# One hybrid-mixer and mixture-of-experts layer in float32: values of mixer A projected tile by tile, the last routing and the last expert pair rearranged

## The diff under test

Mixer A's values (groups 4 and 5) are projected per tile, between the norms and transposes of the tiles, and its queries and keys after that. The third chunk of w_in is loaded after the second tile of x, the transposed rows take w_in in plain row order, and the first norm writes without a permutation. The last tile is transposed and routed in halves. The gain of the second norm is applied on DVE before the scale is known, and the scale on ACT. Routing products go to the score banks with counters of their own. The places of the first two pairs are found before those of the others. For the last two pairs the gate weights are loaded and multiplied before the up weights, and the last down weights arrive as column halves in other ring slots. The last pair's rows aren't scattered: they are multiplied by a matrix `choiceT` (slot to token, with the weights) into eight banks; the other rows are read back after pair 14's scatter. The final row scaling is all on DVE. Cut to its core:

```diff
-    for i in range(NT + 1):
-        plan += [("ln1", i)] if i < NT else []
-        plan += [("hT", i - 1)] if i else []
-        plan += [("table",)] if i == 1 else []
-    plan += project(A, range(6))
+    plan = [("table",), ("ln1", 0), ("ln1", 1), ("hT", 0)]
+    for i in range(NT):
+        values = project(A, (4 + i // 2,))[i % 2 * KC // 2:(i % 2 + 1) * KC // 2]
+        plan += values[0:2]
+        plan += [("ln1", i + 2)] if i + 2 < NT else []
+        plan += [("hT", i + 1)] if i + 1 < NT else []
+        plan += values[2:]
+    plan += project(A, range(4))
...
-    plan += [("h2T", last), ("slot", last - 1), ("norm2", last), ("route", last), ("pick", last), ("rank", last),
-             ("slot", last), ("slots",), ("count",), ("weights", last - 1), ("weights", last)]
+    plan += [("slot", last - 1, 0), ("route", last, 0), ("h2T", last, 1), ("ln2", last), ("route", last, 1),
+             ("gain", last), ("norm2", last), ("pick", last), ("rank", last),
+             ("slot", last, 0), ("slots", 0), ("slot", last, 1), ("slots", 1), ("count",),
+             ("weights", last - 1), ("weights", last)]
...
-    win_d = w_in[0].rearrange("(p c) n -> p c n", c=KC)
+    win_d = w_in[0].rearrange("(c p) n -> p c n", p=P)
...                                                                        # SP
+                if i == 1:
+                    load_in(2)
+            for g in (0, 1, *range(3, 12)):
+                load_in(g)
...
+            def gate_then_up(q):
+                b0 = 2 * (q % 2)
+                sp.wait_ge(s_gu, q - 1)
+                for z in range(2):
+                    load_gate_up(sp, 2 * q + z, b0 + z, (0,))
+                for z in range(2):
+                    dst, src = expert_chunks(2 * q + z, b0 + z)[1]
+                    sp.dma_start(dst, src).then_inc(s_uplast[b0 + z], 16)
...
+            gate_then_up(PAIRS - 2)
+            pair_down(last_it - 1, 1)
+            pair_down(last_it, 0)
+            gate_then_up(PAIRS - 1)
+            sp.wait_ge(s_gu, PAIRS - 1)
+            for half in range(2):
+                for z in range(2):
+                    src = expert_chunks(E - 2 + z, 0)[2][1]
+                    cols = slice(half * 512, (half + 1) * 512)
+                    sp.dma_start(lastdown[z][:, :, cols], src[:, :, cols]).then_inc(s_dnlast[half], 16)
+            sp.wait_ge(s_down, PAIRS - 2)
+            sp.wait_ge(s_yst[0], 16 * (PAIRS // 2))
+            sp.wait_ge(s_yst[1], 16 * (PAIRS // 2 - 1))
+            for i, k in read_order:
+                r0 = k * S + i * P
+                sp.dma_start(ybuf[i][:, k, :], y_d[r0:r0 + P, :]).then_inc(s_yg[2 * i + k], 16)
...                                                                        # ACT
+                elif kind == "norm2":
+                    act.wait_ge(s_gain, 2 * i + 2)
+                    act.wait_ge(s_rs2, i + 1)
+                    act.activation(hrow[:, i % 2, :], hrow[:, i % 2, :], ACT.Copy, scale=rs[:, 1, i:i + 1]).then_inc(s_h2, 1)
...                                                                        # PE
+            gate_then_up(PAIRS - 1)
             turn_hidden(last_it, 1)
-            down_products(last_it, 1)
+            down_products(last_it, 1, final=True)
+            for i, half in last_order:
+                o = bank[last_bank[(i, half)]]
+                cols = slice(half * 512, (half + 1) * 512)
+                if i == NT - 1:
+                    for k in range(2):
+                        pe.wait_ge(s_yg[2 * i + k], 16)
+                        pe.matmul(o[:], diagonal[:, k, :], ybuf[i][:, k, cols], start=(k == 0), stop=False)
+                pe.wait_ge(s_ylast, half + 1)
+                pe.matmul(o[:], choiceT[:, i, :], yrow[:, 1, cols],
+                          start=(i < NT - 1), stop=True).then_inc(s_comb, 1)
...                                                                        # DVE
+            for n, (i, k) in enumerate(read_order[0:2 * (NT - 1)]):
+                dve.wait_ge(s_yg[2 * i + k], 16)
+                dve.scalar_tensor_tensor(out=x2[:, i, :], in0=ybuf[i][:, k, :], scalar=comb[:, i, k:k + 1],
+                                         in1=x2[:, i, :], op0=ALU.mult, op1=ALU.add).then_inc(s_sum, 1)
+            def chosen(i):
+                for half in range(2):
+                    dve.wait_ge(s_comb, last_order.index((i, half)) + 1)
+                    half_row = x2[:, i, half * 512:(half + 1) * 512]
+                    dve.tensor_tensor(half_row, bank[last_bank[(i, half)]][:], half_row, ALU.add).then_inc(s_fin, 1)
```

More of the change, by code:

```diff
@@ L101, in plan_front @@
                 if i:
-                    plan.append(("h2T", i - 1))
+                    plan += [("h2T", i - 1, 0), ("h2T", i - 1, 1)]
+                if i >= 2:
+                    plan.append(("weights", i - 2))
                 between = half(0)[2:]
@@ L318, in hybrid_layer @@
         s_sum, s_sq3, s_orow, s_out = map(sem, ("s_sum", "s_sq3", "s_orow", "s_out"))
+        s_uplast = [sem(f"s_uplast{b}") for b in range(4)]
+        s_dnlast = [sem(f"s_dnlast{h}") for h in range(2)]
+        s_gatelast, s_choice, s_choiceT, s_chosen = map(sem, ("s_gatelast", "s_choice", "s_choiceT", "s_chosen"))
+        s_dhalf, s_ylast, s_comb, s_fin = map(sem, ("s_dhalf", "s_ylast", "s_comb", "s_fin"))
         def landed(eng, item, n=1):
@@ L385, in _ @@
                     sp.dma_start(lnb[:], ln1.to_broadcast([P, D])).then_inc(s_ln1b, 16)
[L387 to L391, removed]
+                if i == 1:
+                    load_in(2)
+            for g in (0, 1, *range(3, 12)):
+                load_in(g)
+                if g == 1:
                     landed(sp, ("table",), 2)
@@ L490, in _ @@
                     sp.wait_ge(s_dacc, 2 * NT * E)
-            for j in range(2):
-                sp.wait_ge(s_yst[j], 16 * (PAIRS // 2))
             for i in range(NT):
[L495 to L503, removed]
+                sp.wait_ge(s_orow, i + 1)
+                sp.dma_start(out[0, i * P:(i + 1) * P, :], orow[i]).then_inc(s_out, 16)
             sp.wait_ge(s_out, 16 * NT)
@@ L565, in _ @@
             pool.wait_ge(s_xzero, 1)
-            pool.wait_ge(s_idx, 1)
             for i in range(NT):
                 pool.wait_ge(s_h2out[i], 16)
+            pool.wait_ge(s_idx, 1)
             gather(0)
             gather(1)
+            pool.wait_ge(s_idx, 2)
             pool.wait_ge(s_dest, 1)
             pool.wait_ge(s_yzero, 16)
-            for pair in range(PAIRS + 1):
+            for pair in range(PAIRS):
                 if pair + 2 < PAIRS:
@@ L733, in _ @@
             pair_steps(last_it, 0)
[L734 to L749, removed]
+            rows_out(last_it, 0)
+            act.wait_ge(s_choiceT, 1)
+            act.activation(pt[:, 1, :], tbank[0][:], ACT.Copy).then_inc(s_chosen, 1)
+            act.wait_ge(s_gatelast, 1)
+            act.activation(gate_act[:, 1, :], sbank[1][:, 0:FE], ACT.Silu).then_inc(s_silu, 1)
+            act.wait_ge(s_yst[1], 16 * last_it)
+            act.wait_ge(s_dhalf, 1)
+            act.activation(yrow[:, 1, 0:512], obank[0][:], ACT.Copy).then_inc(s_ylast, 1)
+            act.wait_ge(s_down, PAIRS)
+            act.activation(yrow[:, 1, 512:1024], obank[1][:], ACT.Copy).then_inc(s_ylast, 1)
+            with act.If(crowded):
+                for n in range(2 * NT):
+                    i, z = divmod(n, 2)
+                    act.wait_ge(s_dturn, n + 1)
+                    act.activation(denseT[:, 4 * z:4 * z + 4, i * P:(i + 1) * P],
+                                   tbank[z][:].rearrange("p (c t) -> p c t", c=4), ACT.Copy).then_inc(s_dhT, 1)
+                with act.Fori(0, E, 1) as e:
+                    for a in range(FT):
+                        act.wait_ge(s_dgu, FT * e + (a + 1))
+                        act.activation(dense_act[:, a, :], pbank[0][:], ACT.Silu).then_inc(s_dsilu, 1)
+                act.wait_ge(s_dacc, 2 * NT * E)
             for i in range(NT):
-                act.wait_ge(s_sum, 2 * i + 2)
+                act.wait_ge(s_fin, 2 * i + 2)
                 if i:
@@ L772, in open_t, with open_r @@
                 return tbank[k % 2]
+            def open_r(k):
+                if k >= 2:
+                    pe.wait_ge(s_rempty, k - 1)
+                else:
+                    pe.wait_ge(s_biased, len(parts) - 1 + (k + len(parts)) % 2)
+                return sbank[k % 2]
             def turn8(item, src):
@@ L934, in _ @@
                                          start=(z == 0), stop=(z == min(i, NT - 1)))
-                    last.then_inc(s_pfull, 1)
+                    last.then_inc(s_rfull, 1)
                 elif kind == "slot":
-                    i = item[1]
-                    o = open_p(P_AT[item])
-                    pe.wait_ge(s_spread, i + 1)
-                    for q in range(PAIRS):
+                    i, z = item[1:]
+                    o = open_r(R_AT[item])
+                    pe.wait_ge(s_spread, i + 1 + z)
```

(171 more changed lines are left out.)

227 lines of the change are left out of this document (129 added, 98 removed).

## What the kernel has to compute

```python
h  = rmsnorm(x, ln1)
proj = h @ w_in                       # 1024 x 3076: q, k, v of four mixers A, B, C, F and a forget gate
o  = [dilated(A), differential(B), moba(C), forgetting(F)]   # 4 heads of 64 each, causal
x  = x + concat(o) @ w_out            # w_out 1024 x 1024
h2 = rmsnorm(x, ln2)
# 4 groups of 8 experts: the best group, and in it the best 2 experts, with softmax weights
out = 0
for e in range(32):
    hid = silu(h2 @ w_gate[e]) * (h2 @ w_up[e])       # 1024 x 256 each
    out = out + combine[:, e:e+1] * (hid @ w_down[e]) # 256 x 1024
return rmsnorm(x + out, ln_f)
```

## Baseline

| what | value |
|---|---|
| median of three runs | 665.77 us |
| the profiled execution | 665.52 us, span 663.7 us |
| PE busy | 558.3 us (84%) |
| DVE, ACT, POOL busy | 206.1, 141.0, 62.7 us |
| HBM read, written | 139.31 MB, 16.81 MB |
| chain that ended last | PE 69%, DMA 18%, DVE 5%, issue 3%, POOL 2% |
| transfers ring<-in_w_down, gate, up | 32, 30, 30 of 1024 KB |

### One profiled run, no edit

The page is one execution under the profiler, slowest core; times in us unless marked ns, Lnnn a source line. Parts: engine busy times, 40 slices in busy tenths (PEclk is TensorE's granted clock), DMA queues, the critical chain, the costliest instruction groups (busy, mean ns, idle before and its releaser), DMA issues.

```text
span 663.7 us, 7103 instructions
## 1 busy us (share of the span) xinstructions
PE 558.3 (84%) x2536; PEld 283.2 (43%) x2536; DVE 206.1 (31%) x628; ACT 141.0 (21%) x355; POOL 62.7 (9%) x86
## 2 busy tenths in 40 slices
PE   3899999999999999999999569997878787888710
PEld 2447446644666655545555425432223222223200
DVE  3110333345555452425556812110010101000137
ACT  4200222323333440313310112111010101011013
POOL 3000000000000000000000211111010111110116
PEclk9999999999999999999998669999797979888965
DMA  9998190100025000701100868999999999999564
GB/s 305 304 317 300 64 307 10 63 1 0 1 71 246 1 1 0 278 9 64 64 1 32 348 235 314 413 419 417 417 417 416 417 409 418 417 414 389 205 230 192
DMA packets 48046, 148.14 MB, mean 223 GB/s; under 512 B 9186, under 2 KB 21474, under 8 KB 39824
## 3 DMA queue, kind: packets, MB, share of 16 engines
q1 hardware_dynamic: 39048, 138.99, 54.1%
q0 software_dynamic: 4608, 8.40, 3.3%
q10 hardware_dynamic: 4360, 0.36, 0.6%
HBM read 139.31 MB, written 16.81 MB: 235 GB/s over the span
## 4 chain that ended last, share of the span: by engine, by line
PE 69%; DMA 18%; DVE 5%; issue 3%; POOL 2%; SPq 1%; ACT 1%; POOLq 0%; DVEq 0%
PE bank_P L808 17%; PE bank_S L986 14%; DMA ring<-in_w_up_dram 13%; PE bank_P L908 8%; PE bank_P L819 6%; PE bank_S L850 4%; PE bank_T L865 3%; PE bank_P L812 2%; PE bank_O L885 2%; PE bank_O L1012 2%; PE bank_P L1012 2%; DMA h_scratch<-hrow 2%; PE bank_P L829 1%; DVE hrow L1107 1%; PE bank_T L952 1%
## 5 line engine op out<-in xcount | busy, mean ns | idle before, releaser
L986 PE MATMUL bank_S<-ring,gb 128*64 128x512 f32 x480 | 121.4, 664 | 37.8 <-DMA ring<-in_w_up_dram 20.4
L808 PE MATMUL bank_P<-hT,ring 128*128 128x512 f32 x256 | 122.0, 610 | 0.7 <-ACT hT L607 0.7
L986 PEld LDWEIGHTS bank_S<-ring,gb 128*64 128x64 f32 x480 | 38.7, 152 | 118.9 <-issue 118.9
L808 PEld LDWEIGHTS bank_P<-hT,ring 128*128 128x128 f32 x256 | 45.6, 194 | 48.4 <-issue 45.8
L655 ACT ACTIVATE sc<-sc,negmax 128x128 f32<-128x128 f32 (+3 forms) x80 | 44.3, 555 | 100.3 <-DVE negmax L1233 100.3
L908 PE MATMUL bank_P<-ring,xo 128*128 128x512 f32 x128 | 60.8, 611 | 1.4 <-DVE hT L1282 1.4
L1233 DVE CUSTOM_DVE_ANT_0 sc<-bank_S,gb 128x128 f32<-128x128 f32 (+3 forms) x80 | 36.4, 489 | 71.4 <-PE bank_S L850 36.5
L1374 DVE COPY sc<-bank_S 128x256 f32<-128x256 f32 x16 | 6.8, 424 | 148.0 <-PE bank_S L994 148.0
L819 PE MATMUL bank_P<-ring,hT 128*128 128x256 f32 x192 | 45.5, 383 | 0.0
L607 ACT ACTIVATE pt<-bank_T 128x128 f32<-128x128 f32 (+3 forms) x64 | 27.3, 430 | 74.2 <-PE bank_T L865 73.8
L819 PEld LDWEIGHTS bank_P<-ring,hT 128*128 128x128 f32 x192 | 35.0, 190 | 9.5 <-issue 5.6
(11 more groups left out here) (163 smaller groups left out, 527.0 us busy)
## 6 DMA issues: line engine op xcount, KB each, us to landing
ring<-in_w_down_dram SPq DMA_DIRECT2D x32, 1024.0 KB, 22.4
ring<-in_w_gate_dram SPq DMA_DIRECT2D x30, 1024.0 KB, 14.3
ring<-in_w_up_dram SPq DMA_DIRECT2D x30, 1024.0 KB, 19.1
ring<-in_w_in_dram SPq DMA_DIRECT2D x11, 1024.0 KB, 13.9
ring<-in_w_out_dram SPq DMA_DIRECT2D x4, 1024.0 KB, 8.0
y_scratch<-junk SPq DMA_DIRECT2D x1, 4096.0 KB, 16.9
ring<-y_scratch SPq DMA_DIRECT2D x8, 512.0 KB, 7.5
gb<-table_scratch SPq DMA_DIRECT2D x3, 1024.0 KB, 6.1
```

Source lines behind the costliest of these rows:

```text
L808: last = pe.matmul(o[:], w[:, step, (g % 2) * P:(g % 2 + 1) * P], hT[:, step, :], start=(step == 0), stop=(step == KC - 1))
L986: last = pe.matmul(half_of(sbank[j], z), x_of(c), gate_up(b)[:, c, :, :], start=(c == 0), stop=(c == KC - 1))
```

## Forecast, written ahead of the run

It took PE's products, then the last routing and row store, then expert-stage transfers and a serial tail as bounds. Its terms gave 665.8 - 11 (front) - 1 (routing) - 16 (tail) = 638 us, range 629 to 648.

## On the chip

The kernel now needs 2.3% less time.

The changed kernel took 649.68 us (median of four runs, 649.57 to 649.85) against 665.08 us for the kernel before (median of four). The ratio is 0.9767, with a 95% interval of 0.9745 to 0.979. The profiled execution's span is 647.8 us, where it was 663.7 us.

The account below looks back on a forecast made before the run.

Parts of the forecast that it names:

- Bounds of the kernel: Whole kernel: PE's products to about 365 us, last routing and row store, transfers at about 417 GB/s until some 615 us, serial tail.
- Front, 11 us forecast: Start: mixer A's values (13.81 us of PE) move into the first 23.6 us, 3.5 us stay behind; about 11 us leave the path.
- Routing, 1 us gained by the forecast: Last routing: faster indices and a row store issued 1 to 2 us sooner, still behind 5 MB of weights, give about 1 us.
- The last down product 8 us sooner: Tail: the last down product comes some 8 us sooner, as only two half down products remain behind the last weights.
- Behind the last down product, about 20 us: Tail: twelve products of 0.86 us, an addition, a norm and a store give about 20 us, against 30.9 us before.
- the read-back's price: Tail: 4 MB of read-back, about 10 us, start after pair 14's scatter, probably set the new end and cost back part.
- 12 us ahead of the last pairs: Before the last expert pairs: the front's 11 us and the routing's 1 us of gain taken together.
- 16 us for the tail: Tail: net gain of about 16 us from the sooner last down product and shorter end, with part cost back by the read-back.

## Afterwards

### Why the prediction was wrong: 638 us forecast, 649.7 measured

**What made the kernel faster.** The main cause is at the end. The last expert pair's rows no longer go to memory and back, and pair 14 is finished early enough for the read-back to run beside pair 15. From the last down product to the end it took 20.4 us instead of 30.9. Taking both back (rows scattered, old order of the last weights) the kernel took 657.5 us instead of 649.7, so the two bring 7.8 us together, and only together: with the old order put back alone it took 657.0 us, with the scatter put back alone 658.2 us (1.7 us of that are one product that ran in part at the lower clock). The second cause is the front: with the old front alone it took 655.1 us, 5.4 us more. These two make 13.2 of the 15.4 us. The rest, about 2 us, is what is left of a larger gain, since the new routing cost 1.3 to 1.9 us. I put the gain to the final scaling without POOL: with the scatter back and that scaling kept, the tail was 27.7 us (28.4 us with the old order of the weights too) against 30.9 before. The traces support it: before, the one of eight sums that ran beside a POOL multiplication took 3.25 us and the others about 1.3; with no multiplication all took about 1.3. No run isolated it.

**Bounds of the kernel: right.** PE set the pace up to the last output product, the transfers in the expert stage (417 GB/s in the slices, after as before), then a serial tail. The front's gain passed through the transfer-bound stage, since that stage's start moved with it: the first gathered rows reached PE 4.85 us sooner and the gate products of pair 13 began 4.9 us sooner.

**Front, 11 us forecast: mis-sized, 5.4 to 6.0 measured.** The forecast moved mixer A's values, 13.8 us of PE, into the time of the norms and left 3.5 us of them behind. The mechanism was right, since these products left the path behind the norms. (The forecast's own terms give 10.3 us and not 11.) The failed step was to take the first 23.6 us as mostly waiting. Between 12.13 and 23.61 us PE was busy for 8.07 of 11.48 us, and the first 12 us can hold no value product, because the first transposes end only then. The queries and keys therefore began 10.2 us later (33.85 against 23.61 us) and themselves took 27.47 instead of 29.86 us. The balance is 13.81 - 10.24 + 2.39 = 6.0 us at the end of the first projections. The 2.39 us were no overlap: the slow first products are now those of the values, which took 15.88 instead of 13.81 us. Why the first ones are slow the traces don't tell, since the granted clock is 1.00 over both stretches (14.78 to 18.56 us now, 23.61 to 26.00 us before). By what PE did from its first transposes on, 2.6 of the 6.0 us were idle time that was filled. The four transposes took 5.2 instead of 7.9 us, the bias table's product of 2.3 us moved ahead of them, and the projections took 0.3 us less. But the first transposes start 2.0 us later, behind the bias table (12.13 instead of 10.16 us). I had looked at waits of the tiles and not at the idle time that PE really had.

**Routing, 1 us gained by the forecast, 1.3 to 1.9 us lost.** The mechanism was right, the sign was not. I said that faster indices would give almost nothing, since the gather waits for a store behind 5 MB of expert weights. The indices came 9.3 us sooner, and the store was issued 1.9 us sooner relative to the last output product; yet it took 12.17 instead of 10.33 us to land. In both kernels it landed some 17 us after the first of the 5 MB of loads was issued (at 364.34 us before, 359.65 us now), so an earlier issue behind them gained nothing. With the old front, so with this part's effect by itself, the last output product ended 1.3 us later and the first rows reached PE 1.9 us later than before the change. The Trainium skill says the same of the queue: its page "DMA: Bandwidth & Descriptors", section "Queues, rings and completion order", has the descriptors of one issuing engine consumed in ring order on each DMA engine. The traces agree: the 512 KB store took 12.17 us behind the loads and 2.8 us when it was issued ahead of them, and the gather then waited for its indices instead.

**The last down product 8 us sooner: wrong, 0.5 us.** I argued that only two half down products would remain behind the last weights. What remained was the up product (3.67 us), the hidden values and the down product, 8.9 us, because pair 15's up weights landed only at 615.2 and 618.5 us. Pair 14's down weights were now ahead of pair 15's gate weights, and those were issued at 593.5 us, after a wait for pair 12's down product. The down halves, issued from 599.5 us, some 5 us after the first up weights (594.8 us), landed in 15.0 to 21.6 us, so partly beside them: the trace has the first landing at 614.5 us and the last at 624.2 us, when the down product had just begun. The same page and section says that completion isn't in order for one issuing engine, only the consumption of descriptors is. The trace agrees: the second load of up weights, issued at 595.6 us, landed at 618.5 us, after the down half issued at 599.5 us, which landed at 614.5 us. What the order of the weights really did was to end pair 14's down product at 610.2 us; with the old order of the last weights put back alone it ended at 624.3 us.

**Behind the last down product, about 20 us: right, but for the read-back's price.** It was 20.4 us. The forecast had taken off some 3 us more for the read-back of the other rows. The read-back did set the new end, as forecast, but nearly in balance with PE: PE waited only 0.36 us for the last tile's blocks, so those 3 us weren't lost.

**The sum.** In spans the change brought 4.9 us ahead of the last pairs (front less routing), 0.5 us up to the last down product and 10.5 us behind it, 15.9 us of 663.7 - 647.8. The forecast had 12 us ahead of the last pairs and 16 us for the tail. The tail's 16 were 8 us for the sooner last product and about 11 behind it, less 3 for the read-back. The 12 us became 4.9, the 8 us became 0.5, and behind the last product 10.5 us were gained and not 8. So 7.1 + 7.5 - 2.5 = 12.1 of the forecast's 28 us are missing.

### What to carry to other kernels

Before moving work into a stretch that looks idle, add up the idle time of that engine inside the stretch, after the first moment when the moved work could start: here it was 3.4 us of 11.5, not most of 23.6. The sum is a guide and no bound: the front gained 6.0 us, since other work left that stretch or ran faster in it. When two changes serve one path (an earlier read-back, and a last piece that needs no read-back), undo each alone and both together; here each alone brought 0.5 us or less and the pair brought 7.8 us. A small transfer that releases the next stage belongs ahead of the large prefetches in its queue; making its partner, here the indices, faster does nothing until then.

### What the runs showed of the hardware that I had not expected

- Weights issued later can land sooner. The second load of the last up weights, issued at 595.6 us, held PE till 618.5 us, while the first of the down halves, issued at 599.5 us, landed at 614.5 us. Splitting the last loads didn't make the parts that were wanted first early.
- The same up product of the last pair, behind nearly the same idle time of PE, ran at two granted clocks. In the changed kernel it took 3.67 us at a granted clock of 1.00 after 3.39 us of waiting. With the last pair scattered it took 5.36 us at 0.70 on average after 3.44 us of waiting, so a part of it ran at the lower level, 1.2 of 2.4 GHz. That single product moves a run by 1.7 us.
- A gather of one pair took 4.37 us with no loads beside it and 8.46 us beside 5 MB of weights.
- A store of 512 KB took 2.8 us when it was issued ahead of 5 MB of loads and 12.2 us behind them.
- A sum of 128x1024 on DVE that took 1.28 us elsewhere took 3.25 us beside a POOL multiplication of 3.14 us.
